# Thirty-two experts in order of their counts; eleven small ones with 64 slots and unsplit fp32 weights

## The chip, the cores and the metric

One core of one Trainium2 chip runs the whole layer in one launch. The metric is device time in microseconds, the median of the runs shown. The fp32 inputs and weights lie in the chip's main memory (HBM). TensorE (PE) multiplies, VectorE (DVE), ScalarE (ACT) and GpSimd (POOL) do the rest, SyncE (SP) issues the plain transfers, and sixteen DMA engines carry them.

## The reference

512 frames of width 1024 pass a mixer (recurrence and two kinds of attention) and then a mixture of experts. The change touches the second half alone:

```python
logits = (x2 @ w_router + b_router)
top_val, top_idx = lax.top_k(logits, TOP_K)            # 4 of 32 experts per frame
gates = jax.nn.softmax(top_val, axis=-1)
...
hb = x2[tok] @ w_exp_in[e] + b_exp_in[e]               # 1024 -> 2048
x_glu, x_lin = hb[:, :D_EXPERT], hb[:, D_EXPERT:]
x_glu = jnp.minimum(x_glu, SWIGLU_LIMIT)
x_lin = jnp.clip(x_lin, -SWIGLU_LIMIT, SWIGLU_LIMIT)
act = x_glu * jax.nn.sigmoid(SWIGLU_ALPHA * x_glu) * (x_lin + 1.0)
return act @ w_exp_out[e] + b_exp_out[e]               # 1024 -> 1024
...
y = y * row_gate[:, None]
out = jax.ops.segment_sum(y, row_tok, num_segments=t)
h = layer_norm(DN_ALPHA * h + ff, ln2_g[l], ln2_b[l])
```

There are 2048 pairs of frame and expert, 64 to an expert on average. An expert has 12 MB of weights: 8 MB in `w_exp_in`, 4 MB in `w_exp_out`.

## The kernel before

The mixer and the router take the first fifth of the time. They leave in SBUF each frame's rank in its experts' queues (`rank`), the gates, and the counts (`count`). Then one block runs the experts 0 to 31 in the order of their numbers; every engine has its own program there, and they meet by semaphores.

**Slots.** An expert gets 128 slots (`SLOTS`). `pick` on POOL (L1484) builds a one-hot matrix `sel` of its slots, PE turns it into row numbers (L1775), DVE writes them to `dst_row` and `slot` (`slots`, L1580), POOL gathers the rows from HBM into `xg` (L1507), and after the second product scatters them, scaled by the gate, into `acc_dram` with an add (L1516). Rows of empty slots are out of bounds and skipped. Experts with over 128 frames would go round a slow loop at the end (`OVER` turns, run only if `over_count`, L1620, finds one).

**Weights.** A 1 MB chunk (128 x 2048 fp32) is the unit. An expert has twelve: eight rows of `w_exp_in` (`IN_CHUNKS`), four pairs of rows of `w_exp_out` (`OUT_CHUNKS`). SP loads them in the order in which PE uses them into a ring `raw` of 12 slots (`load`, L1297 to L1303), and waits for each until the slot's last chunk is free.

**Splitting.** PE multiplies in a one-pass format (fp32r). To keep fp32's precision each chunk is split: ACT copies it rounded to `hi` (L1392), DVE writes the rest to `lo` (L1577), each into a ring of 4 (`PARTS`); a chunk may be split when PE has used the chunk four before it. `x` and the activations are split in the same way (`x_hi`, `x_lo`, `a_hi`, `a_lo`). `products` (L1797 to L1815) then does hi by hi, hi by lo and lo by hi: 12 matmuls of 128 x 512 per chunk. A slot of `raw` is free for SP once `lo` is written, so some four chunks before PE uses them.

**Order on PE.** Step i (L1863) runs the first product of expert i (8 chunks, the pick of expert i+2 after two of them), the bias (L1848), the turning of the next expert's rows (`turn_x`), the second product of expert i-1 (4 chunks), and the turning of expert i's activations (`turn_act`). The other engines' programs have a `step` each that follows this order, so that between two small jobs there is always a chunk to split. The second product of expert 31 stands alone at the end; then sums, the last LayerNorm and the output.

```python
for s, w, new in ((s_hi, w_hi, True), (s_hi, w_lo, False), (s_lo, w_hi, False)):
    for n in range(banks):
        at = 512 * (banks * m + n)
        last = pe.matmul(psum[:, bank + n, :], s[:, k, :], w[:, at:at + 512],
```

Of the kernel before, what the change touches and what calls it, by code (L numbers as in the profile page):

```python
# [15 lines left out]
P = 128  # L16
# [9 lines left out]
E = 32  # L26
# [12 lines left out]

def most_over():  # L40


    best = 0
    for k in range(1, MORE_PER_EXPERT + 1):
# [27 lines left out]

WIN_ORDER = [0, 1, 6, 7, 8, 4, 5, 2, 3]
# [16 lines left out]
NCONST = C_EPS + 1  # L90
# [38 lines left out]
def constant_table():  # L129
# [14 lines left out]
    c[:, C_EPS] = RMS_EPS  # L144
    return c
# [44 lines left out]
def hybrid_layer(nc, t, out):  # L190
# [4 lines left out]
    with ctx:  # L195
# [27 lines left out]
        ov_int = sb("ov_int", [P, OVER + 1], I32)  # L223
        limit = sb("limit", [P, 1])
# [171 lines left out]
        def stream(turn, c0):  # L396

            return c0 + EXP_CHUNKS * turn
# [5 lines left out]
        def raw_full(turn, c0):  # L404

            return 16 * (c0 // RAW + 1) + 16 * (EXP_CHUNKS // RAW) * turn
# [6 lines left out]
        with mix, nc.Block() as block:  # L413
# [318 lines left out]
            def _(dve):  # L732
# [242 lines left out]
                dve.tensor_copy(count[:, :], psum[:, 2, 0:E])  # L975
                dve.memset(e_one[:, :], 1.0)
# [17 lines left out]
            def _(pe):  # L994
# [202 lines left out]
                for j in range(NT):  # L1197
                    last = pe.matmul(psum[:, 2, 0:E], ones_b[:, :], hot_b[:, j, :], start=(j == 0), stop=(j == NT - 1))
# [29 lines left out]
        b_out = eb("b_out", [P, D])  # L1228
        a_hi = eb("a_hi", [P, KD, SLOTS], F32R)
# [29 lines left out]
        over_known, over_ready, pool_steps = sem("over_known"), sem("over_ready"), sem("pool_steps")  # L1259

# [9 lines left out]
        off2 = eb("off2", [P, NT])  # L1270
        y_hi_done, y_lo_done, selT_built, selT_ready = (
# [4 lines left out]
        off_ready, normed = sem("off_ready"), sem("normed")  # L1276
        scaled2, shifted_even, shifted_odd = sem("scaled2"), sem("shifted_even"), sem("shifted_odd")

        MAIN = EXP_CHUNKS * E
# [12 lines left out]

        with ex, nc.Block() as block:

            @block.sync
            def _(sp):
                def load(src, turn, c0):  # L1297
# [7 lines left out]
                def first_matrix(e, c):  # L1305
                    return t["w_exp_in"][e, P * c:P * c + P, :]

                def second_matrix(e, c):
                    return t["w_exp_out"][e, :, :].rearrange("(p k) n -> p k n", p=P)[:, 2 * c:2 * c + 2, :]
# [6 lines left out]
                def rows(w, e, r0, n):  # L1316
                    return w[bass.ds(e, 1), r0:r0 + n, :].rearrange("a r n -> (a r) n")

# [13 lines left out]
                with sp.Fori(1, E - 1) as i:  # L1332
                    for c in range(half, IN_CHUNKS):
                        load(rows(t["w_exp_in"], i, P * c, P), i - 1, begins(1) + c)
                    for c in range(OUT_CHUNKS):
                        load(pairs(i - 1, c), i - 1, begins(1) + IN_CHUNKS + c)
                    for c in range(half):
                        load(rows(t["w_exp_in"], i + 1, P * c, P), i - 1, begins(2) + c)
                    bias(i, i)
                for c in range(half, IN_CHUNKS):  # L1340
                    load(first_matrix(E - 1, c), 0, begins(E - 1) + c)
                bias(E - 1, E - 1)
                for e in (E - 2, E - 1):
                    for c in range(OUT_CHUNKS):
                        load(second_matrix(e, c), 0, begins(e + 1) + (IN_CHUNKS if e < E - 1 else 0) + c)
# [8 lines left out]
                sp.wait_ge(chunk_used, 1)  # L1354
                for i in range(NT):
                    sp.dma_start(b_out[E * i:E * i + E, :], t["b_exp_out"]).then_inc(b_out_in, 16)
                sp.wait_ge(lo_done, begins(E - 1) + RAW - IN_CHUNKS + 3)
# [5 lines left out]
                with sp.If(more > 0):  # L1363
# [4 lines left out]
                    with sp.Fori(0, OVER) as n:  # L1368
                        e = sp.value_load(ov_int[0:1, bass.ds(n, 1)], min_val=0, max_val=E - 1)
                        bias(E + n, e)  # L1370
                        for c in range(EXP_CHUNKS):
                            if c < IN_CHUNKS:
                                load(rows(t["w_exp_in"], e, P * c, P), n, MAIN + c)
# [12 lines left out]
            def _(act):  # L1386
                def part(turn, c0):

                    act.wait_ge(raw_in[ring_slot(c0)], raw_full(turn, c0))
                    if c0 >= PARTS:  # L1390
                        act.wait_ge(chunk_used, stream(turn, c0) - (PARTS - 1))
                    act.activation(hi[:, c0 % PARTS, :], raw[:, ring_slot(c0), :], ACT.Copy).then_inc(hi_done, 1)  # L1392

                def x_part(v):
                    act.wait_ge(xT_ready, v + 1)
                    act.activation(x_hi[:, :, :], psum[:, 6:8, :].rearrange("p a (b s) -> p (a b) s", s=SLOTS),
                                   ACT.Copy).then_inc(x_hi_done, 1)

                def a_part(v):
                    act.wait_ge(aT_ready, v + 1)  # L1400
                    act.activation(a_hi[:, :, :], psum[:, 6:8, :].rearrange("p a (b s) -> p (a b) s", s=SLOTS),
                                   ACT.Copy).then_inc(a_hi_done, 1)

                def gated(v):

                    act.wait_ge(hidden_ready, v + 1)
                    act.activation(by_run(glu), of_run(psum[:, 0:2, :]), ACT.Gelu_apprx_sigmoid).then_inc(gated_ready, 1)

                def scale_y(v, turn, c0, col):
# [3 lines left out]
                    act.activation(ye[:, :].rearrange("p (a n) -> p a n", a=2), psum[:, 4:6, :], ACT.Copy,  # L1413
                                   scale=slot[:, col, 1:2]).then_inc(y_scaled, 1)
# [12 lines left out]
                def step(i, last=False):  # L1427
                    for c in range(AHEAD, IN_CHUNKS + AHEAD):
# [540 lines left out]
```

## Time and profile before

| | us |
|---|---|
| median of 3 runs | 1451.55 (1451.40 to 1451.92) |
| the profiled execution | 1451.75 |
| its span, first to last instruction | 1450.0 |
| PE busy | 1415.5 (98%) |
| DVE busy | 1215.9 (84%) |
| ACT busy | 972.0 (67%) |
| POOL busy | 515.6 (36%) |

The profile is one execution. "Busy" is the time in which an engine has an instruction running; of matmuls the ends are modelled, so neighbours overlap in the rows and their true pitch is the distance of their starts. A group's row gives its count, its busy time (overlaps counted once), the mean of one instruction, and the idle time before them with what ended it. The chain that ended last runs over PE for 78% of the span, 72% in the matmuls of line 1812. DMA is the mean busy share of the sixteen engines, and GB/s what they moved.

### The profile page before, as it was taken

The page shows a single profiled execution, that of the slowest core. Times are in us where ns is not written, and L with a number is a line of the kernel's source. Part 1 is how long each engine was busy: PE and PEld are TensorE (multiplying, and loading weights), DVE is VectorE, ACT ScalarE, POOL GpSimd, SP SyncE. Part 2 cuts the span into 40 slices and gives each one's busy share as a digit, 9 for nine tenths or more (in the row PEclk, how much of TensorE's full clock was granted, in tenths as well). Part 3 has the DMA queues.
Part 4 walks back from the last instruction along what each step waited for, and adds up shares of the span by engine and source line. Part 5 has one row for each costly group of instructions (what it writes and reads, how often), then busy time and mean ns, then how long its engine had stood idle before and what let it go on. Part 6 is the DMA issues. An engine that isn't in the chain of part 4 may idle for free.

```text
span 1450.0 us, 20330 instructions
## 1 busy us (share of the span) xinstructions
PE 1415.5 (98%) x6451; PEld 1086.9 (75%) x6451; DVE 1215.9 (84%) x1001; ACT 972.0 (67%) x703; POOL 515.6 (36%) x317
## 2 busy tenths in 40 slices
PE   6999989999999999999999999999999999999996
PEld 3466554778888888888888888888888888888873
DVE  5633367699999999999999999999999999999985
ACT  2245750277777777777777777777777777777762
POOL 4501124143333444444344444333444443334001
PEclk9999999999999999999999999999999999999998
DMA  7221136489999999999999999999999999999943
GB/s 256 86 62 56 43 127 243 175 335 370 369 372 378 373 371 382 366 380 376 377 373 380 368 376 375 376 371 382 374 376 367 364 368 365 373 371 369 360 128 123
DMA packets 85598, 450.85 MB, mean 311 GB/s; under 512 B 13781, under 2 KB 28379, under 8 KB 36419
## 3 DMA queue, kind: packets, MB, share of 16 engines
q1 hardware_dynamic: 75054, 431.39, 77.7%
q0 software_dynamic: 9072, 16.44, 4.5%
q10 hardware_dynamic: 1444, 2.66, 0.6%
q8 instruction: 15, 0.25, 0.1%
q14 instruction: 13, 0.10, 0.0%
HBM read 443.92 MB, written 23.13 MB: 322 GB/s over the span
## 4 chain that ended last, share of the span: by engine, by line
PE 78%; DVE 1%; DVEq 0%; issue 0%; ACT 0%; ACTq 0%
PE banks L1812 72%; PE banks L1781 2%; PE banks L1787 2%; PE banks L1848 1%; PE banks L1916 1%; PE banks L1794 0%; PE banks L1921 0%; DVE raw L1746 0%; PE banks L1775 0%; DVE glu_lin L1612 0%; DVE raw L1742 0%; DVEq L1616 0%; ACT hi L1392 0%; DVE glu_lin L1618 0%; ACT raw L1476 0%
## 5 line engine op out<-in xcount | busy, mean ns | idle before, releaser
L1577 DVE TENSOR_TENSOR lo<-raw,hi 128x2048 fp32r<-128x2048 f32 x383 | 863.4, 2288 | 68.5 <-ACT hi L1392 66.7
L1392 ACT ACTIVATE hi<-raw 128x2048 fp32r<-128x2048 f32 x382 | 729.8, 1920 | 243.0 <-PE banks L1812 243.0
L1812 PE MATMUL banks<-hi,x_hi 128*128 128x512 f32 x1040 | 285.2, 395 | 2.8 <-DVE glu_lin L1612 1.5
L1812 PE MATMUL banks<-lo,x_hi 128*128 128x512 f32 x1040 | 278.9, 389 | 0.0
L1812 PE MATMUL banks<-hi,x_lo 128*128 128x512 f32 x1040 | 278.8, 389 | 0.0
L1496 POOL TENSOR_SCALAR sel<-cst,rank_e 128x128 bf16<-128x128 f32 x120 | 222.3, 1865 | 118.9 <-issue 118.9
L1812 PEld LDWEIGHTS banks<-lo,x_hi 128*128 128x128 f32 x1040 | 195.2, 188 | 41.3
L1812 PEld LDWEIGHTS banks<-hi,x_lo 128*128 128x128 f32 x1040 | 195.2, 188 | 41.2
L1812 PEld LDWEIGHTS banks<-hi,x_hi 128*128 128x128 f32 x1040 | 190.4, 188 | 39.8 <-issue 3.5
L1516 POOL DMA_INDIRECT acc_dram<-ye,dst_row x31 | 50.0, 1612 | 365.7 <-ACT ye L1413 365.7
L1812 PE MATMUL banks<-hi,a_hi 128*128 128x512 f32 x496 | 156.2, 396 | 0.0
L1812 PE MATMUL banks<-hi,a_lo 128*128 128x512 f32 x496 | 153.2, 390 | 0.0
L1812 PE MATMUL banks<-lo,a_hi 128*128 128x512 f32 x496 | 153.1, 390 | 0.0
L1812 PEld LDWEIGHTS banks<-lo,a_hi 128*128 128x128 f32 x496 | 93.1, 188 | 20.1
L1812 PEld LDWEIGHTS banks<-hi,a_lo 128*128 128x128 f32 x496 | 93.1, 188 | 19.7
L1067 PE MATMUL banks<-hT,raw 128*128 128x512 f32 x240 | 105.9, 598 | 0.0
L1812 PEld LDWEIGHTS banks<-hi,a_hi 128*128 128x128 f32 x496 | 90.7, 188 | 17.4 <-issue 0.2
L1067 PEld LDWEIGHTS banks<-hT,raw 128*128 128x128 f32 x240 | 45.6, 193 | 55.2 <-issue 54.0
L1490 POOL COPY rank_e<-rank 128x4 f32 (+1 forms) x30 | 53.8, 1795 | 89.7 <-PE banks L1775 89.7
L1507 POOL DMA_INDIRECT xg<-h_dram,dst_row x32 | 36.4, 1138 | 106.1 <-PE banks L1781 104.4
L1499 POOL COPY tok<-gate_parts 128x12 bf16 (+1 forms) x30 | 67.3, 2244 | 6.2 <-issue 5.9
L798 DVE SCALAR_TENSOR_TENSOR raw<-raw 128x1280 f32<-128x1280 f32 x4 | 7.2, 1802 | 60.3 <-ACT raw L586 60.3
(278 smaller groups left out, 1193.1 us busy)
## 6 DMA issues: line engine op xcount, KB each, us to landing
raw<-in_w_exp_in SPq DMA_DIRECT2D x256, 1024.0 KB, 7.6
raw<-in_w_exp_out SPq DMA_DIRECT2D x128, 1024.0 KB, 7.3
raw<-in_w_in SPq DMA_DIRECT2D x9, 1024.0 KB, 7.7
raw<-in_w_out SPq DMA_DIRECT2D x4, 1024.0 KB, 5.0
x<-in_x SPq DMA_DIRECT2D x4, 512.0 KB, 6.2
h_dram<-x SPq DMA_DIRECT2D x4, 512.0 KB, 3.3
bias_in<-bias_dram SPq DMA_DIRECT2D x128, 3.0 KB
raw<-acc_dram SPq DMA_DIRECT2D x4, 512.0 KB, 5.2
```

What stands on the lines that cost most here:

```text
L1067: last = pe.matmul(bank, w[:, k, P * half:P * half + P], hT[:, k, :], start=(k == 0), stop=(k == KD - 1))
L1392: act.activation(hi[:, c0 % PARTS, :], raw[:, ring_slot(c0), :], ACT.Copy).then_inc(hi_done, 1)
L1490: pool.tensor_copy(rank_e[:, :], rank[:, :, bass.ds(e, 1)].rearrange("p i a -> p (i a)"))
L1496: pool.tensor_scalar(sel[:, i, :], cst[:, C_IOTA:C_IOTA + SLOTS], rank_e[:, i:i + 1], None, ALU.is_equal)
L1499: pool.tensor_copy(tok[:, :, 6:9], gate_parts[:, :, :, bass.ds(e, 1)].rearrange("p i m a -> p i (m a)"))\
L1507: pool.indirect_dma_start(xg[:, :], None, h1_dram, bass.IndirectOffsetOnAxis(ap=dst_row[:, col:col + 1], axis=0), bounds_check=SEQ - 1, oo ...
L1516: pool.indirect_dma_start(acc_dram, bass.IndirectOffsetOnAxis(ap=dst_row[:, col:col + 1], axis=0), ye[:, :], None, bounds_check=SEQ - 1, o ...
L1577: dve.tensor_tensor(lo[:, c0 % PARTS, :], raw[:, ring_slot(c0), :], w_hi.bitcast(F32), ALU.subtract).then_inc(lo_done, 1)
L1781: last = pe.transpose(psum[:, 6 + k // 4, P * (k % 4):P * (k % 4) + P], xg[:, P * k:P * k + P], ident)
L1787: last = pe.transpose(psum[:, 6 + k // 4, P * (k % 4):P * (k % 4) + P], lin[:, P * k:P * k + P], ident)
L1812: last = pe.matmul(psum[:, bank + n, :], s[:, k, :], w[:, at:at + 512], start=(first and m == 0 and new), stop=(closes and m == steps - 1 ...
L1848: last = pe.matmul(psum[:, n, :], one_row[r, :], bias_in[r, :], start=False, stop=True)
```

## The change

The experts 0, 1 and 2 keep their places. The other 29 are ordered by count: PE ranks them by two small matmuls in expert 0's product, DVE writes the list `order`, and SP and POOL read each expert's number from it at run time. Eleven places are `small`: 3, 6, 9, ... 30 and 31, and the eleven lowest counts go there. So from place 3 on the pattern is small, big, big.

A small expert has 64 slots (`HALF`). Its weights aren't split: PE takes the chunk from `raw` as it landed, as plain fp32, and `x_few` and `a_few` are plain fp32 too, 64 columns wide. `few_products` does four matmuls per chunk, each with 64 stationary columns and 512 moving ones; two of them write the two halves of the partitions, so they stand at the array's columns 0 to 63 and 64 to 127. The slot of `raw` is free when PE has used the chunk. Nothing is done for these chunks on ACT and DVE; for the big experts' chunks all stays, and the rings `hi` and `lo` pass over the small ones (`ROOM`, `SPLIT`). Turns, gathers, scatters and the steps between the products shrink to 64 rows or 512 columns where the expert is small. The loops have three steps in a body. `over_count` takes 64 as the limit of the small places. With the fixed inputs the reference gives these the counts 49, 46, 45, 41, 39, 38, 36, 36, 29, 27 and 24, and the largest of all is 112.

```diff
+def small(p):
+
+    return FIXED <= p < E and (p % GROUP == 0 or p == E - 1)
...
+SPLIT = [c0 for c0 in range(MAIN) if not small(OF[c0])]
+SPLIT_NO = {c0: b for b, c0 in enumerate(SPLIT)}
+
+ROOM = {c0: SPLIT[b - PARTS] for b, c0 in enumerate(SPLIT) if b >= PARTS}
...
-                    sp.wait_ge(lo_done, stream(turn, c0) - (RAW - 1))
+                    before = c0 - RAW
+                    if c0 < MAIN and not small(OF[before]):
+                        sp.wait_ge(lo_done, split_no(turn, before) + 1)
+                    else:
+                        sp.wait_ge(chunk_used, stream(turn, c0) - (RAW - 1))
                     sp.dma_start(dst, src).then_inc(raw_in[s], 16)
...
+                step(0, 1, 0, 1, 2)
+                sp.wait_ge(order_known, 1)
+                steps(0, 2, LOOP_FROM - 2)
+                with sp.Fori(0, LOOPS) as j:
+                    steps(j, LOOP_FROM, GROUP)
...
                     act.wait_ge(raw_in[ring_slot(c0)], raw_full(turn, c0))
-                    if c0 >= PARTS:
+                    if c0 >= MAIN:
                         act.wait_ge(chunk_used, stream(turn, c0) - (PARTS - 1))
+                    elif c0 in ROOM:
+                        act.wait_ge(chunk_used, stream(turn, ROOM[c0]) + 1)
...
-                pick(FIRST, FIRST)
+                pool.wait_ge(order_known, 1)
+
+                def pick_at(turn, p):
+                    v = place_of(turn, p)
+                    if p < E:
+                        e = pool.value_load(order[0:1, bass.ds(v, 1)], min_val=0, max_val=E - 1)
+                    else:
+                        e = E
+                    pick(v, e, few=small(p))
+
+                pick_at(0, FIRST)
                 gather(2)
...
                 for q in range(2, IN_CHUNKS + AHEAD - 1):
+                    if q == 3:
+                        rank_counts()
                     part(0, q)
                     if q == TURN_AT:
-                        over_count()
+                        order_out()
...
+                def few_products(turn, c0, bank, banks, steps, s, k0, first, closes=False):
+
+                    pe.wait_ge(raw_in[ring_slot(c0)], raw_full(turn, c0))
+                    w = raw[:, ring_slot(c0), :]
+                    for m in range(steps):
+                        for n in range(banks // 2):
+                            for h, r in enumerate(HALVES):
+                                b = banks // 2 * h + n
+                                at = 512 * (banks * m + b)
+                                last = pe.matmul(psum[r, bank + b, :], s[:, k0 + m, :], w[:, at:at + 512],
+                                                 start=(first and m == 0), stop=(closes and m == steps - 1))
+                    last.then_inc(chunk_used, 1)
...
+                        if small(p):
+                            few_products(turn, begins(p) + c, 0, 4, 1, x_few, c, c == 0)
+                        else:
+                            products(turn, begins(p) + c, 0, 4, 1, x_hi, x_lo, c, c == 0)
```

In the program as built, PE's first product of one expert begins like this before (in the loop over the experts; `hi` and `lo` are the split chunk, `x_hi` and `x_lo` the split rows):

```order
L1800 ISA [waits lin_ready,gated_ready,x_lo_done,x_hi_done]
L1812 MATMUL banks<-hi,x_hi 128x512 [waits lo_done,hi_done]
L1812 MATMUL banks<-hi,x_hi 128x512 x3
L1812 MATMUL banks<-lo,x_hi 128x512 x4
L1812 MATMUL banks<-hi,x_lo 128x512 x4
```

And like this at the first small place, place 3:

```order
L2011 MATMUL banks<-raw,x_few 64x512 [waits gated_ready,raw_in0,lin_ready,x_hi_done]
L2011 MATMUL banks<-raw,x_few 64x512 x3
L2011 MATMUL banks<-raw,x_few 64x512 [waits raw_in1]
L2011 MATMUL banks<-raw,x_few 64x512 x3
L1954 MATMUL banks<-tok,sel 128x9 [waits slots_ready,sel_ready,y_scaled]
L1954 MATMUL banks<-tok,sel 128x9 x3
L2011 MATMUL banks<-raw,x_few 64x512 [waits raw_in2]
```

Twelve matmuls per chunk that wait for ACT and DVE became four that wait for the landing of the chunk (`raw_in`); the pick with its three waits stands after two chunks as before.

POOL at the start of the experts' stage, before (`sel` of expert 3 is built here, then expert 2's rows are gathered):

```order
L1507 DMA xg<-h_dram,dst_row 128x1024 [waits xT_ready]
L1531 MEMSET one_row 128x128
L1490 COPY rank_e<-rank 128x4
L1496 TENSOR_SCALAR sel<-cst,rank_e 128x128 x4
L1499 COPY tok<-gate_parts 128x4x3
L1507 DMA xg<-h_dram,dst_row 128x1024 [waits xT_ready]
```

and now:

```order
L1624 DMA xg<-h_dram,dst_row 128x1024 [waits xT_ready]
L1649 MEMSET one_row 128x128
L1655 TENSOR_LOAD order [waits order_known]
L1655 ISA x2
L1603 ISA
L1603 COPY rank_e<-rank 128x4
L1612 TENSOR_SCALAR sel<-cst,rank_e 128x128 x4
L1615 ISA
L1615 COPY tok<-gate_parts 128x4x3
L1624 DMA xg<-h_dram,dst_row 128x1024 [waits xT_ready]
```

The pick of place 3, and the gather behind it, moved behind a wait for `order_known` and a load of the expert's number.

SP in the loop now, where it loads chunks into slots that a small expert's chunks held and then into slots of a big one's (before, every load waits for `lo_done`):

```order
L1384 ISA [waits chunk_used]
L1384 DMA raw<-in_w_exp_in 128x2048
L1381 ISA
L1384 ISA [waits lo_done]
L1384 DMA raw<-in_w_exp_out 128x2048
```

The slots of a small expert come free when PE has used them, no longer four chunks earlier.

## Rows read from the trace of the kernel before

**Rows 1.** The page, part 2: GB/s moved in 40 equal slices of the span.

```profile
GB/s 256 86 62 56 43 127 243 175 335 370 369 372 378 373 371 382 366 380 376 377 373 380 368 376 375 376 371 382 374 376 367 364 368 365 373 371 369 360 128 123
```

**Rows 2.** Windows: busy time of PE, PEld, DVE, ACT, POOL; clock, DMA share, GB/s.

```profile
306.00:320.00 14.00, 12.52 (x62) 9.99 (x61) 13.03 (x14) 9.49 (x6) 9.60 (x6) 1.00 1.01 417
1365.00:1379.00 14.00, 14.00 (x68) 11.67 (x67) 13.13 (x8) 11.40 (x7) 1.61 (x1) 1.00 1.01 421
400.00:1300.00 900.00, 900.00 (x4297) 734.59 (x4296) 835.65 (x592) 682.16 (x409) 368.95 (x206) 1.00 0.99 373
```

**Rows 3.** Waits of the SP queue: line, releaser, us in total, times, longest.

```profile
SPq L1303 <- DVE lo L1577: 797.5, 338, 6.0
```

**Rows 4.** Timeline in one expert: start, us, engine, line; PEld loads weights.

```profile
706.14 0.87 PEld L1812 LDWEIGHTS banks<-lo,x_hi 128*128 128x128 f32 x4
706.36 1.07 PE L1812 MATMUL banks<-lo,x_hi 128*128 128x512 f32 x4
...
709.08 1.07 PE L1812 MATMUL banks<-lo,x_hi 128*128 128x512 f32 x4
```

**Rows 5.** Timeline: biases of experts 0 and 31.

```profile
315.58 0.39 PE L1848 MATMUL banks<-bias_in,one_row 4*128 4x512 bf16 x4
...
1395.86 0.39 PE L1848 MATMUL banks<-bias_in,one_row 4*128 4x512 bf16 x4
```

**Rows 6.** Groups by line: the split, and fp32 matmuls of the mixer.

```profile
L1577 DVE TENSOR_TENSOR lo<-raw,hi 128x2048 fp32r<-128x2048 f32 x383 | 863.4, 2288 | 68.5 <-ACT hi L1392 66.7 <-PEq L413 1.4
L1392 ACT ACTIVATE hi<-raw 128x2048 fp32r<-128x2048 f32 x382 | 729.8, 1920 | 243.0 <-PE banks L1812 243.0
...
L1114 PE MATMUL banks<-raw,y 128*128 128x512 f32 x128 | 55.6, 592 | 0.0
```

**Rows 7.** Timeline: fp32 matmuls of 32 rows, three groups and one.

```profile
1421.29 2.00 PE L1794 MATMUL banks<-b_out,gateT 32*128 32x512 f32 x12
...
1431.37 1.98 PE L1794 MATMUL banks<-b_out,gateT 32*128 32x512 f32 x4
```

**Rows 8.** Line 1303, the loads: ns min/median/max, first and last start; landing.

```profile
L1303 SPq DMA_DIRECT2D raw<-in_w_exp_in x244: 328/333/376, 295.3 to 1354.4; - x122
...
L1303 SPq DMA_DIRECT2D raw<-in_w_exp_out x128: 327/333/430, 302.1 to 1379.5; - x128
...
DMA to landing us min/median/max: 4.9/7.6/11.2
```

**Rows 9.** DMA queues: gathers and scatters (q0); load of the sums.

```profile
q0 software_dynamic: 9072, 16.44, 4.5%
...
raw<-acc_dram SPq DMA_DIRECT2D x4, 512.0 KB, 5.2
```

**Rows 10.** Timeline at the start: POOL's first pick, DVE's parts 2 to 6.

```profile
295.26 11.09 DVE L1577 TENSOR_TENSOR lo<-raw,hi 128x2048 fp32r<-128x2048 f32 x5
...
298.82 0.98 POOL L1490 COPY rank_e<-rank 128x4 f32<-128x4 f32 x1
...
306.50 8.28 POOL L1496 TENSOR_SCALAR sel<-cst,rank_e 128x128 bf16<-128x128 f32 x4 [6.71 <-issue]
...
314.92 0.20 POOL L1499 COPY tok<-gate_parts 128x12 bf16<-128x12 bf16 x1
...
323.89 0.25 PE L1775 MATMUL banks<-tok,sel 128*128 128x9 bf16 x4
```

**Rows 11.** Timeline at the end: loads, scatter, sums, and PE behind them.

```profile
1379.87 1.87 SPq L1356 DMA_DIRECT2D b_out<-in_b_exp_out  x4
...
1386.69 0.35 SPq L1347 DMA_DIRECT2D raw<-in_ln_g  x1
...
1410.93 1.57 POOL L1516 DMA_INDIRECT acc_dram<-ye,dst_row  x1 [33.99 <-ACT ye L1413]
...
1417.01 1.76 SPq L1352 DMA_DIRECT2D raw<-acc_dram  x4
...
1423.23 1.13 PE L1916 MATMUL banks<-raw,cst 128*128 128x512 f32 x2
```

More of the change, by code:

```diff
@@ L144, in constant_table @@
     c[:, C_EPS] = RMS_EPS
+    key = np.array([1e6 * max(FIXED - e, 0) + E - 1 - e for e in range(E)], np.float32)
+    c[:, C_KEY:C_KEY + E] = key
+    c[:E, C_KEY_OWN] = key
+    c[:, C_PLACE:C_PLACE + E] = np.argsort(sorted(range(E), key=small))
     return c
@@ L1343, in _, with steps @@
-                for e in (E - 2, E - 1):
-                    for c in range(OUT_CHUNKS):
-                        load(second_matrix(e, c), 0, begins(e + 1) + (IN_CHUNKS if e < E - 1 else 0) + c)
+                        load(rows(after, c), turn, begins(p + 1) + c)
+                    bias(place_of(turn, p), mine)
+                def steps(turn, first, n):
+                    e = [expert_at(turn, p) for p in range(first - 1, first + n + 1)]
+                    for m in range(n):
+                        step(turn, first + m, *e[m:m + 3])
+                    return e[n:]
@@ new lines, in _ @@
+                step(0, 1, 0, 1, 2)
[3 more added lines that the diff above has]
+                    steps(j, LOOP_FROM, GROUP)
+                end = LOOP_FROM + GROUP * LOOPS
+                before, mine = steps(0, end, E - 1 - end)
+                for c in range(half, IN_CHUNKS):
+                    load(rows(mine, c), 0, begins(E - 1) + c)
+                bias(E - 1, mine)
+                for c in range(OUT_CHUNKS):
+                    load(pairs(before, c), 0, begins(E - 1) + IN_CHUNKS + c)
@@ L1346, in load_affine @@
+                for c in range(OUT_CHUNKS):
+                    load(pairs(mine, c), 0, begins(E) + c)
                 def load_affine():
@@ L1661, in _ @@
-                step(1)
-                with dve.Fori(2, E - 1) as i:
-                    step(i)
-                step(E - 1, last=True)
-                for c in range(AHEAD, OUT_CHUNKS):
-                    part(0, begins(E) + c)
-                dve.wait_ge(chunk_used, begins(E) + 1)
+                        part(turn, c0)
+                    if p < E - 1:
+                        slots(i + 2)
+                    for c0 in parts_of(p, 5, IN_CHUNKS - 2):
+                        if p == 1 and c0 == begins(1) + PARTS + 2:
+                            a_part(0)
+                        part(turn, c0)
@@ new lines, in step @@
+                    clip(i, small(p))
+                    for c0 in parts_of(p, IN_CHUNKS - 1, IN_CHUNKS - 1):
+                        part(turn, c0)
+                    swiglu(i, small(p))
+                    if not small(p + 1) and p < E - 1:
+                        x_part(i + 1)
+                    for c0 in parts_of(p, IN_CHUNKS, EXP_CHUNKS - 2):
+                        part(turn, c0)
+                    if not small(p):
+                        a_part(i)
+                for p in range(1, LOOP_FROM):
+                    step(0, p)
+                    if p == 1:
+                        over_count()
```

469 lines of the change are left out of this document (304 added, 165 removed).

## The prediction

> **What bounds the kernel now.** I read the slices first. From about 300 to 1370 us the transfers run at an even 360 to 380 GB/s [rows 1]: one stage, the experts, that decides all. The windows say who sets its pace: from 400 to 1300 us PE is busy 900.00 of 900 us at full clock (1.00, 2.4 GHz), while the sixteen DMA engines stand at 0.99 and 373 GB/s [rows 2]. Both look full, so the next view has to part them. SP, which issues the loads, waited 797.5 us for slots that DVE had not yet freed [rows 3]; a load lands in 7.6 us (median), and a slot comes round only after twelve chunks, some 34 us [rows 8]. Landed data therefore wait for PE; ACT too idles 243.0 us for PE [rows 6]. And where slots came free in a burst the same engines moved 417 and 421 GB/s [rows 2]. So PE is the bound, and transfers have about 12% in hand (421 against 373). That the share reads 0.99 at both rates means that a busy engine is not one at its limit.
>
> From the bias of expert 0 to that of expert 31 it is 1395.86 - 315.58 = 1080.3 us for 31 experts: 34.85 us each [rows 5]. A chunk of twelve matmuls takes 709.08 - 706.36 = 2.72 us [rows 4], twelve chunks 32.6 us; the rest is turning, bias and picks.
>
> **PE after the change.** An fp32 matmul of 128 x 512 makes two records, one after the other 55.6 / 128 = 0.434 us apart [rows 6]. A small expert's chunk has 4 matmuls, so 8 records: 3.47 us in single file, 1.74 us if the two column halves run side by side. That they do is not in the trace. The nearest row is on other strips of the array: at 1421.29 three groups of four fp32 records, on three strips of 32 rows, took 2.00 us, as long as the single group at 1431.37 (1.98 us) [rows 7]. So fp32 matmuls on disjoint parts of the array do run together, wholly. I take 1.74 us; the bounds are 1.74 and 3.47. The pairs' order (two records on one half, two on the other) costs nothing if starts keep program order: the second record of one half runs beside the first of the other.
>
> 11 experts x 12 chunks x (2.72 - 1.74) = 129 us less on PE. If PE stayed the bound: 1451.75 - 129 = 1322 us. The shorter turns of small experts give under 3 us more, which I leave out. ACT and DVE lose 132 splits of 1.92 and 2.29 us [rows 6]; they wait for PE today, so that alone gives nothing.
>
> **Transfers after the change.** The bytes stay. A 1.049 MB chunk at 417 to 421 GB/s takes 2.50 us. Gathers and scatters hold all sixteen engines for 4.5% of 1450 = 65 us [rows 9], 2.0 us per expert. An expert thus needs 12 x 2.50 + 2.0 = 32.0 us of transfer. Three places (small, big, big) need 96.1 us of transfer and 3 x 34.85 - 11.8 = 92.8 us of PE. **The bound passes from PE to the transfers**, by a little. PE will wait some 3 us per three places, most where ACT waits for a late chunk and its scaling of the last output, for which PE's next pick waits, stands behind that.
>
> The sum by the transfers: 244 + 128 = 372 loads are issued here, the first at 295.3 [rows 8]. 372 x 2.50 + 65 = 995 us, so without a pause they end at 1290.6. They can't run freely while all experts are big: until place 3, about 94 us, PE's 34.85 us per expert against 32.0 holds them back by 8%, 7.7 us. The last chunk lands at about 1298.
>
> **The start.** POOL's first pick now waits for the order. That is written after DVE's part 6, which ended at 295.26 + 11.09 = 306.35 [rows 10], plus about 2 us of new small DVE work. From `rank_e` to `tok` the pick took 315.12 - 298.82 = 16.3 us [rows 10] (6.7 of it idle), so it is done by about 325, where PE used it at 323.89 [rows 10]. PE stands for about 2 us behind it. The gather queued behind the pick goes out at about 326, and PE wants its rows at about 340; it is covered. SP's wait for the order comes when the ring is full, and its loads of expert numbers lie in its 797.5 us of waiting [rows 3]: nothing. The last chunk: 1300.
>
> **The end.** Today the last weights are issued at 1379.5 [rows 8], PE works them off until 1421, and the `b_out` and LayerNorm loads and the scatter pass meanwhile [rows 11]. After the change PE is through 2 us after the last landing, and that cover is gone: 1.5 MB of `b_out` and LayerNorm vectors (3.7 us at 421 GB/s) and the sums (5.2 us [rows 9]) come behind the last weights, at 1300 + 3.7 + 5.2 = 1309. PE began the sums at 1423.23, 1.0 us after they had landed (1417.01 + 5.2) [rows 9, 11]; now at 1310. From there to the end of the span it was 1450.0 - 1423.2 = 26.8 us: 1337. With the 1.75 us around the span, the profiled execution would be at **1339 us**, 113 us or 7.8% under its 1451.75 (the median of the runs is 0.2 us lower). Each 0.05 us on a load is 19 us on the end, so this is the number to get wrong: at 400 GB/s, between 373 and 421, it is 2.62 us and 1384. The forecast's own range is 1322 (PE the bound throughout) to 1384.
>
> **Rivals.**
> *Single file (slower).* If the two halves don't run together, a small chunk takes 3.47 us, 0.75 more than today: 132 x 0.75 = 99 us, **1551 us**. For it: no row shows two column halves at once, and both halves read the same 128 partitions of two different 512-column streams, while the strips of [rows 7] read different partitions. Against it: those rows, and each half has its own place in the array. It decides from 2.72 us per small chunk on.
> *Weight loads in the open.* If the 8 weight loads of a small chunk (64 columns, so about half of the 0.188 us of a full one; [rows 4] has four in 0.87 us) can't overlap the running half, a chunk takes 1.74 + 8 x 0.095 = 2.50 us, and the gain is 132 x 0.22 = 29 us: **1423 us**. Against it: today's loads lie wholly under running matmuls of the same rows [rows 4]. The Trainium skill has a rule for it: in "TensorE: Matmul & The Clock Gate", part 3, LDWEIGHTS overlaps with MATMULs in flight only when the row group differs, and two column halves share theirs. By that rule the sum would be 1423 us. The trace disagrees for whole-array matmuls, and no row shows it for halves.
> *Transfers at their limit already.* If the 0.99 of [rows 2] is the truth and 417 to 421 GB/s holds only in bursts, loads go on at 34.85 us per expert, and only the lead of the ring is won: today the last weights land at about 1388 and PE ends at 1421, so some 30 us: **1422 us**. Against it: slots are waited for, not data [rows 3, 8]. The Trainium skill speaks for this rival: "DMA: Bandwidth & Descriptors", Specifications, puts the limit of HBM per core at about 358 GB/s, by which a chunk needs 2.93 us and nothing is won by faster products. The trace's 373 over 900 us and 421 over 14 us already pass that figure.
> *It doesn't do what it says.* A small place with over 64 frames would start the slow loop, some 13 rounds of over 35 us, past 1790 us. The counts of the reference (at most 49 there) exclude it with these inputs.
>
> **How the numbers follow.** Forecast 68%; transfers at their limit 12%; loads in the open 7%; single file 12%; the slow loop or another mishap 1%. Forecast alone leaves too much out, so the range takes in the two middling rivals: 1320 to 1423, 87%; the gap to 1551 is left out. A measurement of this kernel tells about 0.2% from no change. Faster by over 0.2%: 68 + 12 + 7 = 87%; within 0.2%: 1%; slower: 12%.
>
> **What would show it.** In the changed profile: matmuls of `x_few` and `a_few` that start in pairs on the two halves, a small chunk in about 1.74 us where its data are there (3.47 for single file, 2.5 for loads in the open); GB/s over the stage of 400 or more (373 for the transfers' limit); SP's wait for slots much shortened, PE idle for landings of `raw` or for `y_scaled` a few us per three places; DVE and ACT down by some 300 and 250 us; a clock that stays at 1.00 in spite of PE's pauses; about 10 us, not 1, from the last weights' landing to the sums. I am wrong if the stage is shorter than 129 us allows, or if PE is still busy all through it.

## The result, and the profile after

The changed kernel takes 1404.38 us (median of 4 runs, 1402.26 to 1407.45) against 1451.47 us: a ratio of 0.9677, 95% interval 0.9654 to 0.9700. It is 47 us faster where 113 were forecast: the right direction, 42% of the size. 1404 lies inside the stated 1320 to 1423 only because that range took in two rivals, and both fall below; the forecast's own 1322 to 1384 misses it. That it is inside is luck.

The page of the changed kernel, its span, part 1 and the GB/s of part 2:

```profile
span 1403.5 us, 18214 instructions
...
PE 1315.5 (94%) x5931; PEld 869.2 (62%) x5931; DVE 905.1 (64%) x860; ACT 719.8 (51%) x582; POOL 444.6 (32%) x317
...
GB/s 263 92 64 30 71 91 277 169 260 375 372 345 379 414 346 397 412 378 391 413 340 399 393 358 405 370 374 406 352 381 404 345 379 407 339 403 400 351 368 138
```

The even rate of [rows 1] has become a saw, with peaks of 400 to 414 and dips to 339 to 358. DVE and ACT lost 311 and 252 us of work, as said, PE 100 us.

Windows of the changed kernel (columns as in [rows 2]): a stretch inside a big place, three stretches of the small place that follows, and the whole stage:

```profile
638.00:650.00 12.00, 12.00 (x60) 9.18 (x60) 10.89 (x13) 8.84 (x6) 9.53 (x5) 1.00 1.02 426
701.00:705.00 4.00, 4.00 (x14) 1.26 (x13) 3.71 (x3) 2.50 (x2) 3.25 (x2) 0.50 0.78 246
705.00:710.00 5.00, 5.00 (x22) 1.51 (x20) 2.08 (x8) 0.00 (x0) 2.46 (x4) 0.82 0.87 246
710.00:715.00 5.00, 4.40 (x22) 1.21 (x18) 0.00 (x0) 0.00 (x0) 1.04 (x3) 1.00 0.73 260
...
400.00:1300.00 900.00, 849.46 (x4001) 586.77 (x3998) 612.45 (x487) 503.24 (x325) 310.64 (x213) 0.97 0.98 384
```

The transfers reach 426 GB/s in the big place, and fall to some 250 in the small one; there the clock is at 0.50, the lower level (1.2 GHz). Over the stage neither bound is met: 384 GB/s, and PE busy 849 of 900 us at a mean clock of 0.97.

PE at the end of a big place and in the first product of a small one (timeline; `a_few` is another small place's second product):

```profile
649.20 7.09 PE L2011 MATMUL banks<-raw,a_few 128*64 128x512 f32 x32
...
692.64 3.65 PE L2011 MATMUL banks<-raw,x_few 128*64 128x512 f32 x16
700.84 0.27 PE L1954 MATMUL banks<-tok,sel 128*128 128x9 bf16 x4 [4.54 <-ACT ye L1524]
701.04 13.36 PE L2011 MATMUL banks<-raw,x_few 128*64 128x512 f32 x48
```

Four chunks take 7.09 us, 1.77 each: products do run in pairs, side by side (that a pair is one product of each half is shown by *Order of the pair* below). But after two chunks PE stands 4.54 us in front of the pick, and the six chunks after that pause take 13.36 us in place of 6 x 1.77 = 10.6: the time at the lower clock.

What PE stood for is in the chain of waits of the changed kernel (start, us, what; "issue" is time in which the engine waited for nothing that the profile shows):

```profile
681.37 16.40 DMA raw<-in_w_exp_out
...
697.87 0.05 ACT hi L1489
...
698.12 1.57 issue
699.69 1.11 ACT ye L1524
...
700.84 0.27 PE banks L1954 x4
701.11 6.45 PE banks L2011 x16
```

The pick waits for `ye`, which ACT scales behind a split (`hi`). That split is of a chunk issued at 681.37 which lands 16.4 us later. It is a second-product chunk that PE wants only after the whole small place: "four chunks ahead" in the list of split chunks now steps over eight chunks that aren't split, so it is twelve ahead in the stream, a full ring.

Waits of PE, of ACT and of the SP queue:

```profile
PE banks L1954 <- ACT ye L1524: 31.2, 9, 4.5
PE banks L2020 <- DMA bias_in<-bias_dram: 12.7, 9, 3.4
...
PE banks L2022 <- DMA bias_in<-bias_dram: 9.9, 10, 1.8
...
ACT hi L1489 <- DMA raw<-in_w_exp_out: 108.0, 30, 11.1
...
SPq L1384 <- DVE lo L1710: 432.5, 164, 10.9
SPq L1384 <- PE banks L2011: 326.1, 83, 12.1
```

SP still waits 758.6 us for slots, against 797.5 [rows 3]: the slots of a small place stay full until PE uses them, so while PE pauses none of those comes free.

**Where the 47 us lie.** The cleanest measure is the time of three places (small, big, big) in the steady part, from the bias of place 6 to that of place 30, eight such periods. The line of the small places' biases, first and last start:

```profile
L2020 PE MATMUL banks<-bias_in,one_row x36: 398/398/398, 510.2 to 1332.0; 4*64 4x512 bf16 x36
```

(1332.0 - 510.2) / 8 = **102.7 us**. The same line of the kernel before, from expert 6 to expert 30:

```profile
L1848 PE MATMUL banks<-bias_in,one_row x100: 384/384/385, 516.4 to 1360.9; 4*128 4x512 bf16 x100
```

(1360.9 - 516.4) / 8 = 105.6 us. (The 34.85 us per expert of [rows 5] took in the first step, which has no second product; in the steady part it is 35.2.) The forecast had 96.1. From place 3 to place 30 are nine periods; nine times 2.8 to 2.9 us and some 8 or 9 us each for place 31 and the end make up most of the gain; the rest, 4.5 us, is place 3. The miss of 1404 - 1339 = 65 us is nearly all in the period too: 9 x 6.6 = 59, if the forecast's 96.1 is taken for each of the nine.

### The profile page after: what moved, and what is told of

It reads as the page before. It is cut to its first block, busy times and chain, and to the rows that moved or that the text cites. A ratio compares the mean times of both kernels' runs of the same rounds, so it can differ in the third digit from the quotient of the medians.

```text
span 1403.5 us, 18214 instructions
## 1 busy us (share of the span) xinstructions
PE 1315.5 (94%) x5931; PEld 869.2 (62%) x5931; DVE 905.1 (64%) x860; ACT 719.8 (51%) x582; POOL 444.6 (32%) x317
## 4 chain that ended last, share of the span: by engine, by line
PE 49%; DMA 20%; issue 3%; SPq 2%; ACT 2%; DVE 2%; DVEq 0%; ACTq 0%
PE banks L1997 32%; DMA bias_in<-bias_dram 15%; PE banks L2011 12%; DMA raw<-in_w_exp_out 5%; PE banks L1964 2%; DVE lo L1710 1%; SPq L1400 1%; ACT hi L1489 1%; SPq L1384 1%; ACT ye L1524 1%; PE banks L1962 1%; PE banks L2161 1%; PE banks L2022 0%; PE banks L2020 0%; PE banks L1979 0%
## 5 line engine op out<-in xcount | busy, mean ns | idle before, releaser
L1710 DVE TENSOR_TENSOR lo<-raw,hi 128x2048 fp32r<-128x2048 f32 x251 | 571.5, 2291 | 192.8 <-ACT hi L1489 176.9
L1489 ACT ACTIVATE hi<-raw 128x2048 fp32r<-128x2048 f32 x250 | 480.7, 1924 | 276.3 <-PE banks L1997 163.1
L1612 POOL TENSOR_SCALAR sel<-cst,rank_e 128x128 bf16<-128x128 f32 x120 | 165.1, 1387 | 97.7 <-issue 97.7
L1997 PE MATMUL banks<-hi,x_hi 128*128 128x512 f32 x672 | 184.5, 396 | 1.5 <-DVE glu_lin L1746 1.5
L2011 PE MATMUL banks<-raw,x_few 128*64 128x512 f32 x736 | 182.0, 652 | 1.5 <-issue 1.5
L1997 PE MATMUL banks<-lo,x_hi 128*128 128x512 f32 x672 | 180.0, 390 | 0.0
L1997 PE MATMUL banks<-hi,x_lo 128*128 128x512 f32 x672 | 179.8, 389 | 0.0
L1997 PEld LDWEIGHTS banks<-lo,x_hi 128*128 128x128 f32 x672 | 126.1, 188 | 27.0
L1997 PEld LDWEIGHTS banks<-hi,x_lo 128*128 128x128 f32 x672 | 126.2, 188 | 26.6
L1997 PEld LDWEIGHTS banks<-hi,x_hi 128*128 128x128 f32 x672 | 122.8, 188 | 26.0 <-issue 2.0
```

What stands on the lines that cost most here:

```text
L1612: pool.tensor_scalar(sel[:, i, :].rearrange("p (a s) -> p a s", a=2), numbers, rank_e[:, i:i + 1], None, ALU.is_equal)
L1710: dve.tensor_tensor(lo[:, c0 % PARTS, :], raw[:, ring_slot(c0), :], w_hi.bitcast(F32), ALU.subtract).then_inc(lo_done, 1)
L2011: last = pe.matmul(psum[r, bank + b, :], s[:, k0 + m, :], w[:, at:at + 512], start=(first and m == 0), stop=(closes and m == steps - 1))
```

## The experiments

Three theories at the outset. Theory 1: small jobs stand behind splits of chunks that haven't landed, PE pauses, the ring stays full and the queue of transfers runs dry. Theory 2: the transfers give no more than the measured mean. Theory 3: the late bias is the cause. "Three places" is always from place 6 to place 30, by the small places' bias line.

**Scaling first** (1391.84 us; 0.9591 of before, 0.9575 to 0.9607). ACT's order at the end of a step ahead of a small place (excerpt; DVE's `a_part` moves forward there too):

```diff
-                    for c0 in parts_of(p, IN_CHUNKS, EXP_CHUNKS - 2):
-                        part(turn, c0)
+                    late = parts_of(p, IN_CHUNKS, EXP_CHUNKS - 2)
+                    if not small(p + 1):
+                        for c0 in late:
+                            part(turn, c0)
                     scale_y(i - 1, turn, begins(p) + IN_CHUNKS, BEHIND - 1 if p == E - 1 else BEHIND, small(p - 1))
                     if p < E - 1:
                         a_part(i, small(p))
+                    if small(p + 1):
+                        for c0 in late:
+                            part(turn, c0)
```

> Ahead of a small place, ACT scales the last output and copies the turned activations before it splits the next three chunks (and DVE takes its part of the activations first too). Theory 1 (a chain at each small place: ACT stands at a split whose chunk is still far back in the transfers' queue, so the scaling is late, PE stands 3 to 4.5 us for its pick and then runs some us at 0.50 of the clock, the small chunks stay in the ring, and the queue of transfers runs dry at about 255 GB/s for 16 us): the pick's wait goes, three places take 97 to 98 us in place of 102.5, the run 1350 to 1368. Theory 2 (transfers can't keep over 384 GB/s): 1400 to 1407, another wait takes the place of this one. Theory 3 (the bias, late behind weights in the same queue, is what holds PE): at most 5 us won, 1397 to 1405.

The pick's wait is gone and 12.5 us with it, a quarter to a third of what theory 1 expected: three places take 100.9, where it had 97 to 98. The waits for the bias grew from 22.6 us (12.7 + 9.9) to 46.8:

```profile
PE banks L2027 <- DMA bias_in<-bias_dram: 46.8, 10, 5.9
```

**Bias first** (1400.38 us; 0.9652, 0.9636 to 0.9668).

```diff
+                    bias(place_of(turn, p), mine)
                     for c in range(half):
                         load(rows(after, c), turn, begins(p + 1) + c)
-                    bias(place_of(turn, p), mine)
```

> SP issues the bias of an expert before the four chunks of the next expert in place of after them; ACT's order is as in the changed kernel. Theory 1: PE's 22.6 us of waits for the bias go, but the pick's wait and the slow clock behind it stay: 1380 to 1400. Theory 2: 1400 to 1407. Theory 3: the larger part of the loss comes back, 1350 to 1375.

Only 4 us: theory 3 falls. The bias's waits went, and the pick's wait took them over, 31.2 us before this edit:

```profile
PE banks L1954 <- ACT ye L1524: 49.6, 9, 6.1
```

**Both** (1382.52 us; 0.9523, 0.9507 to 0.9539).

> Both edits. Theory 1: PE stands nowhere for over 1 us in a period, the clock stays at 1.00, and three places take 95 to 97 us, the bound of the transfers at 420 GB/s: 1335 to 1352. Theory 2: 1400 to 1407. Theory 3: as with the bias alone, within 5 us.

Together 22 us, more than 12.5 + 4: each had hidden the other. But three places take 100.2, not theory 1's 95 to 97, and a third wait has come up, for DVE's rest of the rows, which stood behind a split in the same way:

```profile
PE banks L1971 <- DVE x_lo L1739: 28.0, 9, 3.2
```

**No far splits** (1379.03 us; 0.9508, 0.9492 to 0.9524, the fastest version here that computes all three products). The splits eight or twelve chunks ahead go behind the small jobs on ACT and DVE everywhere. DVE, for instance (excerpt):

```diff
+                    if small(p):
+                        if p < E - 1:
+                            slots(i + 2)
+                        for c0 in parts_of(p - 1, IN_CHUNKS, EXP_CHUNKS - 2):
+                            part(turn, c0)
...
-                    for c0 in parts_of(p, IN_CHUNKS - 1, IN_CHUNKS - 1):
+                    for c0 in [] if far else parts_of(p, 7, 7):
                         part(turn, c0)
                     swiglu(i, small(p))
...
+                    for c0 in parts_of(p, 5, 6) if far else []:
+                        part(turn, c0)
```

> Both edits of before, and the splits that lie more than four chunks ahead in the stream of loads (those that step over a small expert's chunks, 8 or 12 ahead) stand behind the small jobs on ACT and DVE wherever they were ahead of them. Theory 1 (small jobs stand behind splits of chunks that are not landed yet): the waits for DVE's row numbers and rests of rows (42 us of idle PE between the second place and the last) fall under 15 us, no half clock, three places in 96 to 98 us, 1342 to 1365. Theory 2 (394 GB/s is what the transfers give, and the waits only show it): 1378 to 1386.

The waits for row numbers and rests went as said. The bias's wait came back (34.9 us), and three places stayed at (1299.3 - 497.8) / 8 = 100.2. Whatever wait is removed, another fills the same time:

```profile
PE banks L2040 <- DMA bias_in<-bias_dram: 34.9, 9, 5.8
```

```profile
L2040 PE MATMUL banks<-bias_in,one_row x36: 398/398/630, 497.8 to 1299.3; 4*64 4x512 bf16 x36
```

**Bias on ACT's queue** (1381.51 us; 0.9521, 0.9506 to 0.9537). SP's `bias` calls in the steps go; ACT issues the four loads of the next expert's bias after `a_part` (excerpt: the call; the splits lie as in the version before).

```diff
                     if p < E - 1:
                         a_part(i, small(p))
+                        bias_at(turn, p + 1)
```

> As the run without far splits, and ACT issues the biases on its own queue, one expert ahead, so that they pass the weights. Theory 1 (a small job behind late weights): PE's 35 us of waits for the bias go and nothing of that size takes their place, since no small job is left behind a late landing; three places in 97 to 98.5 us (90.3 us of weight packets at 0.3134 us, 6.4 of gathers and scatters, 0.5 of small ones), 1350 to 1364. Theory 2 (the waits only show that the transfers are full at 397 GB/s): another wait takes the bias's place, three places stay at 100 us, 1376 to 1384.

Theory 2's side: no bias is waited for, other waits took its place (again `x_lo`, 20.5 us), and three places take 99.9. That is a floor of about 100 us which isn't made by any one wait.

**Two passes** (1373.22 us with the bias on SP's queue, 1371.86 on ACT's; one run each, like every version below). PE gets less work:

```diff
-for s, w, new in ((s_hi, w_hi, True), (s_hi, w_lo, False), (s_lo, w_hi, False)):
+for s, w, new in ((s_hi, w_hi, True), (s_hi, w_lo, False)):
```

> Both edits, and of the big experts' products the third pass (rounded weights by the rest of the rows) is left out, so PE has some 22 us less work in three places and only the transfers can hold them. Theory 1: the transfers keep about 420 GB/s outside gathers and scatters, three places in 95 to 97 us, 1328 to 1345, unless PE's pauses cost it the clock. Theory 2: 384 GB/s, 102 us for three places, 1398 to 1407.

> As the run with the biases on ACT's queue, and the big experts' third pass is left out, so that PE needs some 72 us for three places. Shows what the loads alone give with this ring. If the loads themselves are the bound: three places in 97 to 98 us as without the edit, 1345 to 1362. If ring and waits hold them, it stays at 100 us, as the run with two passes before (100.7).

With 22 us less for PE three places still take 100.3 and 100.2 us: neither theory 1's 95 to 97 nor theory 2's 102 in the first, and no 97 to 98 in the second. The second run, three places and the stage:

```profile
L2054 PE MATMUL banks<-bias_in,one_row x36: 398/398/398, 482.1 to 1284.1; 4*64 4x512 bf16 x36
```

```profile
500.00:1200.00 700.00, 573.98 (x2510) 357.22 (x2511) 479.15 (x384) 391.53 (x259) 228.47 (x168) 0.92 1.00 397
```

PE is idle for 126 of 700 us, the DMA share is 1.00, and the rate is 397 GB/s. The loads stand in a full queue: from issue to landing one takes 26.0 us (median), where it was 7.6 before [rows 8]. Yet SP waits 601 us for slots here too:

```profile
raw<-in_w_exp_in SPq DMA_DIRECT2D x256, 1024.0 KB, 26.0
```

```profile
SPq L1384 <- DVE lo L1734: 433.2, 221, 5.5
SPq L1384 <- PE banks L2045: 167.8, 80, 6.5
```

So a wait for slots doesn't tell whether the transfers have room; the time from issue to landing does. The second expectation would put a stay at 100 us down to the ring and the waits. But the version without moved rows, below, has the same ring and the same order of jobs and takes 90.5. So the 100 us are the transfers', though the queue holds weights and the same engines show 426 in stretches. Something beside the weights takes the difference.

**Fewer bytes.** Half of each small chunk is loaded, first as 64 of 128 partitions (1486.04 us), then as half of the columns (1370.11 us). The rest of the chunk stays as it lies in the ring, so the outputs are not the layer's and only the times count. The edit of the first:

```diff
+                    if c0 < MAIN and small(OF[c0]):
+                        dst, src = dst[FEW], src[FEW]
```

> The changed kernel, with 64 of 128 partitions loaded of each small expert's chunks (the other rows stay as they lie in the ring): 16% of the bytes less, all waits and orders as they are. Theory 1 and theory 2 both: transfers need some 82 us for three places, so landings are early, no pick waits, PE is the bound as in the first working: 1315 to 1335. If something in the small products themselves costs PE the time (slow clock without a wait, weight loads): 1370 to 1400, with PE busy throughout.

> The changed kernel, with half of each small expert's chunk loaded (the first 1024 columns, or the first of the two rows; the rest stays as it lies in the ring), on all 128 partitions this time. 16% of the bytes less, waits and orders as they are. If landings are what hold PE (theories 1 and 2): pick and bias are not waited for, no half clock, PE is the bound, three places in 93 to 95 us, 1315 to 1335. If PE loses the time in the small products themselves: 1370 to 1400 with PE busy throughout.

The first missed both of its ranges and says nothing on the theories; it made the transfers slower. Stretches with small and with big loads:

```profile
756.00:764.00 8.00, 8.00 (x44) 6.23 (x43) 5.57 (x4) 6.24 (x6) 1.63 (x2) 1.00 1.02 189
...
776.00:784.00 8.00, 6.79 (x37) 4.60 (x37) 7.75 (x11) 6.80 (x5) 2.48 (x3) 1.00 1.02 426
```

Half the partitions move at less than half the rate, so at these rates half a chunk takes 2.8 us and a whole one 2.5. The Trainium skill ("SBUF — State Buffer", Door 1: The DMA port swizzle) says that partitions 0 to 63 reach only half of the sixteen ports; the rows, 189 against 426 GB/s, agree.

The second missed its 1315 to 1335: three places took 98.7 us, PE waiting 33.3 us for biases that SP issued late. The expectation of no wait was wrong: with fewer bytes the bias, behind SP's waits for slots, was a bound of its own.

**Fewer bytes, and the bias on ACT's queue** (1329.04 us): half of the columns, in the version with the bias on ACT's queue and no far splits.

> The run with the biases on ACT's queue, and half of each small expert's chunk is loaded (the rest stays as it lies in the ring). Fewer bytes alone left three places at 99.2 us (PE waited for the bias), less work of PE alone at 100.5 (the transfers never idle). If there are two bounds close together, the transfers and PE with its waits for the bias, then both edits at once give PE's own bound: three places in 93 to 95 us, PE idle under 10 us, 1316 to 1335. If something else holds both: 97 us or more, 1350 to 1370.

As expected of two bounds close together. Three places take (1255.6 - 498.3) / 8 = 94.7 us, PE is busy 793 of 800 us at full clock:

```profile
L2056 PE MATMUL banks<-bias_in,one_row x36: 398/398/398, 498.3 to 1255.6; 4*64 4x512 bf16 x36
```

```profile
400.00:1200.00 800.00, 792.87 (x3854) 554.84 (x3852) 589.80 (x473) 476.44 (x313) 361.18 (x206) 1.00 0.92 353
```

This is the PE half of the prediction: 1322 forecast if PE were the bound, 1329 measured.

**No rows moved** (1281.98 us). The two-pass kernel with the bias on ACT's queue, and gathers and scatters that skip every row but frame 0 (the outputs are not the layer's). The argument that changes, in the gather's call and in the scatter's:

```diff
-bounds_check=SEQ - 1
+bounds_check=0
```

> The run with the biases on ACT's queue and two passes (transfers never idle, three places 100.5 us), and gathers and scatters move only frame 0 (the bound on row numbers is 0 in place of 511), so that the weights have the transfers nearly alone. If the gathers and scatters cost their packets' time (6.2 us of 100) and a weight chunk the 2.57 us that its packets take on average: 93 to 95 us, 1300 to 1330. If they pass beside the weights: 99 to 101 us and 1365 to 1375. If the 3% of weight packets that take about 0.59 us in place of 0.31 come from meeting gathers and scatters, these go too and it is 91 to 92 us.

Three places fall from 100.2 to (1201.3 - 477.5) / 8 = 90.5 us, nearest to the last of the three expectations (91 to 92), and still under it:

```profile
L2054 PE MATMUL banks<-bias_in,one_row x36: 398/398/398, 477.5 to 1201.3; 4*64 4x512 bf16 x36
```

```profile
500.00:1200.00 700.00, 612.10 (x2783) 379.73 (x2783) 526.32 (x429) 422.80 (x282) 304.58 (x183) 0.95 1.02 419
```

419 GB/s now hold for 700 us. 36 chunks in 90.5 us is 2.51 each: the forecast's price of a chunk was right. The gathers and scatters cost 9.7 us of three places, where their packets were counted with 6.0.

**Gathers alone** (1314.85 us) and **scatters alone** (1338.18 us): the bound at 0 for the one and 511 for the other.

> As the run in which gathers and scatters moved only frame 0 (90.8 us for three places, against 100.5 with both), but the gathers move all their rows; the scatters still only frame 0. If the extra cost goes by packet time (0.16 us for a gathered row, 0.327 for a scattered one): gathers cost a third of 9.7, 94 us and 1313 to 1322. If only the scatters, which read, add and write, slow the weights: 92.5 to 93.0 (2 us for the gathers' packets), 1298 to 1308. If only the gathers do: 96 to 97, 1335 to 1350.

> The other way round: the scatters move all their rows, the gathers only frame 0. By packet time: 97.3 us for three places, 1340 to 1352. If only the scatters slow the weights beyond their packets: 98 to 99, 1350 to 1362. If only the gathers do: 94.5 to 95, 1318 to 1328.

Their bias lines, gathers first:

```profile
L2054 PE MATMUL banks<-bias_in,one_row x36: 398/398/398, 478.7 to 1232.5; 4*64 4x512 bf16 x36
```

```profile
L2054 PE MATMUL banks<-bias_in,one_row x36: 398/398/399, 483.1 to 1252.6; 4*64 4x512 bf16 x36
```

and their queue lines, in the same order, and that of the run with neither:

```profile
q0 software_dynamic: 7728, 8.18, 1.9%
```

```profile
q0 software_dynamic: 7728, 8.33, 3.4%
```

```profile
q0 software_dynamic: 7728, 0.07, 0.4%
```

94.2 us with gathers, 96.2 with scatters: they cost 3.7 and 5.7 us of three places, together 9.4 of the 9.7. Their packets take 1.5% of 1312.9 and 3.0% of 1336.2 us, 1.8 and 3.9 us per three places (three of 32 and of 31 issues). So each kind costs 1.8 to 1.9 us more than its packets, 0.6 us per issue, whether 4 KB rows are read or are read, added and written. It is not one of the two alone that slows the weights; the shares by packet time fitted the gathers (94 said) and came 1.1 us too high for the scatters (97.3). About half of the extra stands in the weights' own packets. From place 6 to place 30 an 8 KB packet took 322 ns on the mean with both kinds of rows moving and 315 with neither; packets of over 400 ns were 2.6% of them, then 0.1%. An engine carries 36 x 128 / 16 = 288 of them in three places, which makes 2.0 us of the 3.7 that the two kinds cost beyond their packets. Why these packets get longer, and where the rest goes, stays open.

**Order of the pair** (1404.40 us):

```diff
-                        for n in range(banks // 2):
-                            for h, r in enumerate(HALVES):
+                        for h, r in enumerate(HALVES):
+                            for n in range(banks // 2):
```

> The changed kernel, with the four products of a small chunk in the order left, left, right, right in place of left, right, left, right. If the halves run side by side and PE starts products in program order: about 2.6 us for a chunk in place of 1.76 (two of each four records pairs find their half taken), nearly the 2.72 of a big one, and 1425 to 1450. If PE picks any product whose half is free, or if the halves never ran side by side: 1.76 us and 1402 to 1407 as in the changed kernel.

No difference, and the starts in the trace tell why: PE starts a product whose half is free ahead of one that still waits. Where a small first product begins at full clock, its first two records start 6 or 7 ns apart in the changed kernel and 13 or 14 ns apart here, as if one more product had been passed over. In the small second products, whose order this edit leaves as it is (two banks, one product to each half), it is 6 or 7 ns in both. So a pair is one product of each half, the starts don't keep program order, and the 2.6 us, which needed that, don't come.

## Why the prediction was half right

- **PE as the bound, and PE after the change: right.** A small chunk takes 1.77 us (1.74 said), and with the transfers relieved PE alone gives 94.7 us for three places and 1329 us (1322 said). The rivals *single file* (3.47 us) and *weight loads in the open* (2.50 us) fall: the 8 weight loads of a chunk, 0.137 us each, add nothing to the four pairs at 0.43 us. The steady pitch of experts before was 35.2, not 34.85 us, which is 1.1 of the 1.9 us by which 94.7 passes the forecast's 92.8. The Trainium skill's rule that LDWEIGHTS overlaps only where the row group differs ("TensorE: Matmul & The Clock Gate", part 3) doesn't hold for these rows, where both halves use all 128 rows.
- **The bound passes to the transfers: right; their size: wrong.** The step that failed is "Gathers and scatters hold all sixteen engines for 4.5% of 1450 = 65 us, 2.0 us per expert". They cost 3.2 us per expert, 9.7 / 3 x 32 = some 104 us (measured in the two-pass version, whose three places take the same 100.2 us as those of the version without far splits). Put into the same sum, that is 39 us more, less some 3.5, since experts 0 to 2 then lag the transfers less: about 1374 us. The version without far splits measures 1379.0. The nearness is partly luck: its last chunk is waited for until 1345.68, some 11 us later than that sum has it, and the way from there to the sums is 5 us shorter. The weights' 2.50 us per chunk measured 2.51; the rival *transfers at their limit already* is wrong as worked (no 2.93 us per chunk) but was right that there was less room than 12%: of the 12% in hand (421 against 373) gathers and scatters took nearly half (419 against 397). Reading SP's 797.5 us as a sign of room failed with it: SP waited 601 us where the transfers were the bound. The figure of about 358 GB/s in "DMA: Bandwidth & Descriptors", Specifications, of the Trainium skill, there half of a stack's 716 for two cores, is passed by the one core here with 419 over 700 us.
- **"PE will wait some 3 us per three places": wrong.** I had named the place (ACT's scaling behind a late chunk), but not that a split can be twelve chunks ahead, nor what follows. PE lost the 4.54 us, then ran at 0.50 of the clock, small slots stayed full and the queue ran dry at 250 GB/s. With the late bias, which hid behind it, that is the way from 100.2 to 102.7 us for three places, and from 1379 to 1404: scaling first alone won 12.5 of these 25 us, and with the bias first 22. What the low clock alone cost was not tried. "A clock that stays at 1.00" and "SP's wait much shortened" failed with it.
- **The start: covered, as said.** The first pick on PE started at 324.45 against 323.89 without a wait in front of it, 0.56 us later, and expert 0's bias was later by the same (316.13 against 315.58). The 2 us of standing behind the pick didn't come.
- **The end: not as said here.** The last weights were issued by 1352.3 and PE began the sums at 1377.36: PE still hid the loads. Behind the sums it was 26.1 us (26.8 said). In the version without far splits, where the transfers do set the pace, the forecast end appears in kind, PE waiting for the last weights and then for the sums, but with 5.4 us between them in place of 10; PE's timeline there:

```profile
1345.68 1.94 PE L2031 MATMUL banks<-raw,x_few 128*64 128x512 f32 x8 [1.27 <-DMA raw<-in_w_exp_out]
...
1351.10 1.98 PE L2181 MATMUL banks<-raw,cst 128*128 128x512 f32 x4 [1.54 <-DMA raw<-acc_dram]
```

## What to carry to other kernels

A share of packet time can fall well short of what a queue costs another (here 6.0 of 9.7 us): before a sum puts two bounds within 5% of each other, price the side traffic by what the main stream loses. A wait for free slots doesn't show that transfers have room; look at the time from issue to landing. When part of a stream leaves a ring or a list, recount every "n ahead" in the order of the loads: the same number may now ask for data that can't be there yet, and whatever stands behind it on that engine waits too. Removing one of several waits that hide each other shows little; the time between two equal points of a period, not the sum of a wait, tells what was won.

## What the runs showed of the hardware

- Two 64-column fp32 products on the two column halves, fed from the same 128 partitions, run wholly side by side: 1.77 us for four of 512 columns, weight loads included, in either order of the halves: a product on the free half started ahead of one that waited.
- Stretches of transfers to 64 partitions moved 189 GB/s where those to 128 moved 426.
- After a pause of 4.54 us the granted clock was at 0.50 from 701 to 705 and 0.82 on the mean to 710, then 1.00 again. Versions with a mean clock of 0.98 and 0.99 over the stage took the same time (1379.0 and 1381.5 us) as long as the transfers set the pace.
- Each gather or scatter of up to 128 rows of 4 KB took some 0.6 us more from the weights' transfers than its own packets last; about half of that is longer packets of the weights (322 against 315 ns).
